# Staging slots for two of an expert's six weight units, copied home by GpSimd

### What does this kernel compute?

```python
def moe_ffn(h, router_w, router_b, w1, b1, w2, b2):
    logits = h @ router_w + router_b
    top_vals, top_idx = lax.top_k(logits, TOP_K)          # 4 of 32
    gates = jax.nn.softmax(top_vals, axis=-1)
    ...                                                    # tokens sorted by expert, padded to blocks of 64
    def expert_block(args):
        xe, e = args                                       # 64 x 1024
        hid = xe @ w1[e] + b1[e]                           # w1[e]: 1024 x 2048
        gate = jnp.minimum(hid[:, :D_EXPERT], SWIGLU_LIMIT)
        up = jnp.clip(hid[:, D_EXPERT:], -SWIGLU_LIMIT, SWIGLU_LIMIT)
        act = gate * jax.nn.sigmoid(SWIGLU_ALPHA * gate) * (up + 1.0)
        return act @ w2[e] + b2[e]                         # w2[e]: 1024 x 1024
    yb = lax.map(expert_block, (xb, block_e)).reshape(rows, d) * row_gate[:, None]
    return jnp.zeros((n + 1, d), h.dtype).at[row_tok].add(yb)[:n]
```

### What was edited?

Three more slots are added (6, 7 and 8) in space that the front used, and the buffers around the loop are laid out anew. Units 4 and 5 of every expert but the first are loaded into slots 6 and 7, first in the expert's order (last in the order for the last expert); GpSimd copies each to slots 4 and 5 in eight pieces of 512 columns once TensorE has used those, and then gathers. In a further block of the same expert the source is the slot itself. Staged units of the next expert wait for that copy. Units 4 and 5 of the second expert are loaded before the routing tables are ready; for this, expert 1 always comes second. VectorE's move of the gathered columns stands later in its loop. The embedding weights go to slot 8 and the gate weights to slots 6 and 7. Some loads and waits of the front move with the buffers.

```diff
-              ("later", np.arange(P)[:, None] % NE > 0)
+              ("later", np.arange(P)[:, None] % NE > 1)
...
-        slot_at = [region(UNIT) for _ in range(6)]
+        ring_at = [region(UNIT) for _ in range(6)]
+        hT_at = region(KD * TOK)
+        qkv_at = region(FT * TOK)
+        u_at = region(KD * TOK)
+        ring_at += [hT_at + UNIT * i for i in range(3)]
+        slot_at = [ring_at[4], ring_at[5], ring_at[0], ring_at[1], ring_at[2], ring_at[3]]
...
+        wp = view(ring_at[8], 2, D)
+        gate_halves = [view(ring_at[6 + c], KD, 512) for c in range(2)]
+        STAGED = (4, 5)
...
+            for u in STAGED:
+                sp.wait_ge(landed[uslot[u]], 16 * (before[uslot[u]] + 1))
+                load(2 + u, u, unit_src(1, u))
             sp.wait_ge(sem("tables_ready"), 1)
+            through = blocks_through(96)
+            for u in range(4):
+                sp.wait_ge(used[uslot[u]], through)
+                load(u, u, unit_src(1, u))
...
-            with sp.Fori(0, NE - 1) as e:
-                for u in range(6):
-                    s = uslot[u]
-                    sp.wait_ge(used[s], through)
+            def expert_weights(place, order):
+                two_before, one_before = blocks_through(place + 94), blocks_through(place + 95)
+                for u in order:
+                    if u in STAGED:
+                        sp.wait_ge(homed[u - 4], two_before + 1)
+                    else:
+                        sp.wait_ge(used[uslot[u]], one_before)
                     src = w1[bass.ds(expert * 4 + u, 1)] if u < 4 else w2[bass.ds(expert * 2 + u - 4, 1)]
-                    sp.dma_start(unit_dst(u), src.rearrange("a p k n -> p (a k) n")).then_inc(landed[s], 16)
+                    load(2 + u if u in STAGED else u, u, src.rearrange("a p k n -> p (a k) n"))
+            with sp.Fori(2, NE - 1) as place:
+                expert_weights(place, (4, 5, 0, 1, 2, 3))
+            expert_weights(NE - 1, range(6))
...
-            with pool.Fori(0, nb) as b:
-                pool.wait_ge(sem("list_ready"), b + 1)
-                pool.wait_ge(sem("xselT_ready"), b + 1)
+            def gather(b):
+                pool.wait_ge(sem("list_ready"), b)
+                pool.wait_ge(sem("xselT_ready"), b)
...
+            for u in STAGED:
+                pool.wait_ge(landed[uslot[u]], 16 * (before[uslot[u]] + 1))
+                pool.sem_inc(homed[u - 4])
+            gather(1)
+            with pool.Fori(1, nb) as b:
+                at = pool.value_load(tab[0:1, bass.ds(b, 1)], min_val=0, max_val=NE - 1)
+                pool.reg_mov(moved_by, (pool.snap(place_before, min_val=0, max_val=NE - 1) + at & 1) * (2 * UNIT))
+                pool.reg_mov(place_before, at)
+                source = pool.snap(moved_by, min_val=0, max_val=2 * UNIT)
+                for u in STAGED:
+                    pool.wait_ge(used[uslot[u]], b)
+                    pool.wait_ge(landed[uslot[u]], at * 16 + 16 * (before[uslot[u]] + 1))
+                    pool.sem_inc(sem("gather_begun"))
+                    for c in range(ring_at[u], ring_at[u] + UNIT, 512):
+                        m = pool.tensor_copy(arena[:, c:c + 512], arena[:, bass.ds(source + c, 512)])
+                    m.then_inc(homed[u - 4], 1)
+                gather(b + 1)
...
                 for u in range(4, 6):
-                    pe.wait_ge(landed[s], e * 16 + 16 * (before[s] + 1))
+                    pe.wait_ge(homed[u - 4], b + 1)
...
             with dve.Fori(0, nb) as b:
...
                 STT(a_sb, u_sb, 1.0, s_sb, ALU.add, ALU.mult).then_inc(sem("act_ready"), 1)
-                dve.wait_ge(sem("xg_ready"), b + 1)
-                dve.tensor_copy(xselT, xg).then_inc(sem("xselT_ready"), 1)
-                take_list(b + 2)
...
                 dve.tensor_reduce(gate_col, gated, AX.X, ALU.add).then_inc(sem("gate_col_ready"), 1)
+                dve.wait_ge(sem("xg_ready"), b + 1)
+                dve.tensor_copy(xselT, xg).then_inc(sem("xselT_ready"), 1)
+                take_list(b + 2)
```

More of the change, by code:

```diff
@@ L100, in sem @@
             return sems[name]
-        arena_words = 53000
+        arena_words = 53192
         arena = ctx.enter_context(nc.sbuf_tensor("arena", [P, arena_words], F32))
@@ L122, in hybrid_layer @@
         UNIT = 4096
-        slot_at = [region(UNIT) for _ in range(6)]
+        ring_at = [region(UNIT) for _ in range(6)]
[3 more added lines that the diff above has]
+        ring_at += [hT_at + UNIT * i for i in range(3)]
+        after_ring = ring_at[8] + UNIT
+        spare_at = region(460)
+        slot_at = [ring_at[4], ring_at[5], ring_at[0], ring_at[1], ring_at[2], ring_at[3]]
         FRONT_SLOTS = 2
@@ L236, in hybrid_layer @@
         dng = colsT[:, 120:121]
[L239 to L257, removed]
@@ L292, in hybrid_layer, with within, take @@
-        Ebc = moe(P // 2).bitcast(BF16)
-        g_sb, u_sb, s_sb, a_sb = moe(512), moe(512), moe(512), moe(512)
-        actT = moe(4, P)
+        def within(at, end):
+            top = [at]
+            def take(*dims):
+                n = int(np.prod(dims))
+                v = view(top[0], *dims) if len(dims) > 1 else arena[:, top[0]:top[0] + n]
+                top[0] += n
+                assert top[0] <= end, (top[0], end)
+                return v
+            return take
+        h2T = view(gate_at, KD, TOK)
@@ new lines, in hybrid_layer @@
+        h2 = view(v_at, 3, D)
+        b12 = arena[:, v_at:v_at + 2 * D]
+        b12c = arena[:, v_at + 2 * D:v_at + 3 * D].bitcast(BF16)
+        b12s = arena[:, big_at + D:big_at + 2 * D].bitcast(BF16)
+        ptok = view(big_at + 2 * D, 3, PLE)
+        rw = view(big_at + 2 * D + 3 * PLE, KD, NE)
+        rbias = small(NE)
+        cnt = rows_in[:, 0:32]
+        keys = rows_in[:, 32:64]
+        routing = within(ring_at[8], after_ring)
+        logit = routing(3, NE)
+        top8 = routing(3, 8)
@@ new lines, in hybrid_layer @@
+        idx8 = routing(3, 8)
+        idxf = routing(3, 8)
+        gates = routing(3, 8)
+        gsum = routing(3)
+        mask = routing(3, NE)
+        gmat = routing(3, NE)
+        pos = routing(3, NE)
+        etmp = routing(3, NE)
+        chosen = routing(3 * TOPK * NE)
+        chosen_g = routing(3 * TOPK * NE)
+        logitT = routing(TOK)
+        Psel1 = routing(3, SLOTS)
+        xsel = routing(512)
+        kept = within(after_ring, spare_at + 460)
+        pT = kept(2, TOK)
+        gmT = kept(TOK)
@@ new lines, in hybrid_layer @@
+        token_ids = small(2).bitcast(BF16)
+        gate_col = small(1)
+        early = within(big_at, big_at + D)
+        posT = early(TOK)
+        PgT = early(TOK // 2).bitcast(BF16)
+        early(32)
+        xselT = early(KD, SLOTS)
+        later = within(v_at, v_at + 3 * D)
+        not_after = later(NE)
+        place = later(NE)
+        Eb = later(SLOTS)
+        Eb3 = later(SLOTS // 2).bitcast(BF16)
+        Eb3f = later(SLOTS)
+        posb = later(3, SLOTS)
+        tab = later(160).bitcast(I32)
@@ new lines, in hybrid_layer @@
+        Psel = later(3, SLOTS // 2).bitcast(BF16)
+        gated = later(TOK)
+        row_rest = later(TOK)
+        Ebc = later(P // 2).bitcast(BF16)
+        token_list = later(SLOTS).bitcast(I32)
+        xg = later(KD, SLOTS)
+        y_parts = [later(256).bitcast(BF16) for _ in range(3)]
+        looped = within(x_at, x_at + 3 * D)
+        g_sb, u_sb, s_sb, a_sb = looped(512), looped(512), looped(512), looped(512)
+        actT = looped(4, P)
+        y_rest = looped(512)
+        tail_sig = [view(ring_at[8] + 3 * D + 512 * i, 512) for i in range(2)]
@@ L295, in hybrid_layer @@
+        ple_moved = view(big_at + 512, 512)[0:64]
         xsel_by_k = xsel.rearrange("s (h m k) -> s h k m", h=2, k=2)
@@ L297, in hybrid_layer @@
         h2_by_k = h2.rearrange("s t (u p k) -> s t u k p", u=4, k=2)
[L298 to L302, removed]
         fng = view(region(D), D)
-        ptok = view(v_at + 2 * D, 3, PLE)
-        b2 = view(x_at, D)
-        pT = moe(2, TOK)
+        wp = view(ring_at[8], 2, D)
+        b2 = view(ring_at[8] + 2 * D, D)
+        gate_halves = [view(ring_at[6 + c], KD, 512) for c in range(2)]
+        STAGED = (4, 5)
         h3T = h2T
@@ L355, in hybrid_layer @@
         landed = [sem(f"weights_landed{s}") for s in range(6)]
+        homed = [sem(f"weights_home{u}") for u in range(2)]
         used = [sem(f"weights_used{s}") for s in range(6)]
@@ L456, in _ @@
             sp.wait_ge(sem("stored"), 16)
-            sp.dma_start(rw.rearrange("p (u k) e -> p u (k e)", k=2), t["router_w"][0].rearrange("(u p k) e -> p u (k e)", p=P, k=2)).then_inc(sem("router_in"), 16)
             sp.dma_start(rbias, t["router_b"].broadcast_to([P, NE])).then_inc(sem("router_in"), 16)
             sp.dma_start(g2_by_k.rearrange("p (u k) -> p u k", k=2), t["norm2_g"][0].rearrange("(u p k) -> p u k", p=P, k=2)).then_inc(sem("router_in"), 16)
+            for i in range(3):
```

(104 more changed lines are left out.)

42 lines of the change are left out of this document (1 added, 41 removed).

### Where does the old version spend its time?

The page is one execution under the profiler, slowest core; times in us unless marked ns, Lnnn a source line. Parts: engine busy times, 40 slices in busy tenths (PEclk is TensorE's granted clock), DMA queues, the critical chain, the costliest instruction groups (busy, mean ns, idle before and its releaser), DMA issues.

```text
span 1590.2 us, 25123 instructions
## 1 busy us (share of the span) xinstructions
PE 1491.1 (94%) x8022; PEld 690.3 (43%) x8023; DVE 515.5 (32%) x1106; ACT 298.9 (19%) x492; POOL 409.3 (26%) x2384
## 2 busy tenths in 40 slices
PE   7999999999999999989899988999998899999898
PEld 5677776676676533222233322223332233322233
DVE  4665323234562452212222221222222222322233
ACT  3224222132410211101111110111111111111123
POOL 1321202012101224422424232333333233423300
PEclk9999999999999999999999999999999999999999
DMA  5234221225584859999969999979999988999971
GB/s 181 103 112 140 95 79 54 85 76 177 184 259 154 324 222 429 428 429 429 429 288 429 429 428 429 428 302 430 429 429 429 428 356 375 429 429 429 428 272 34
DMA packets 72034, 477.64 MB, mean 300 GB/s; under 512 B 7530, under 2 KB 18339, under 8 KB 47331
## 3 DMA queue, kind: packets, MB, share of 16 engines
q1 hardware_dynamic: 68982, 466.99, 71.8%
q0 software_dynamic: 2480, 8.98, 2.0%
q10 hardware_dynamic: 528, 1.05, 0.2%
HBM read 470.12 MB, written 6.62 MB: 300 GB/s over the span
## 4 chain that ended last, share of the span: by engine, by line
PE 61%; DMA 33%; DVE 3%; ACT 2%; issue 1%; POOL 0%; SPq 0%; DVEq 0%; ACTq 0%; POOLq 0%
PE ps L662 59%; DMA arena<-in_moe_w 32%; PE ps L1121 1%; DMA arena<-in_w_in 1%; DVE arena L1651 1%; DMA arena<-in_state_delta 1%; DVE arena L1568 0%; DVE arena L1648 0%; ACT arena L1313 0%; DVE arena L1713 0%; DMA arena<-in_x_prompt 0%; PE ps L855 0%; DVE arena L1652 0%; PE ps L795 0%; PE ps L1183 0%
## 5 line engine op out<-in xcount | busy, mean ns | idle before, releaser
L662 PE MATMUL ps<-arena 128*64 128x512 f32 (+11 forms) x7678 | 1447.0, 461 | 82.2 <-DMA arena<-in_moe_w 72.3
L662 PEld LDWEIGHTS ps<-arena 128*64 128x64 f32 (+7 forms) x7678 | 648.4, 144 | 870.4 <-issue 555.0
L652 POOL COPY arena<-arena 128x8 f32 x2240 | 317.5, 207 | 657.1 <-issue 657.1
L1933 DVE TENSOR_SCALAR arena<-ps 128x512 f32<-128x512 f32 x35 | 24.2, 692 | 377.6 <-PE ps L662 377.6
L1439 ACT ACTIVATE arena<-arena 128x512 f32<-128x512 f32 x35 | 22.0, 630 | 418.6 <-DVE arena L1933 418.6
L1444 ACT ACTIVATE arena<-ps,arena 128x512 bf16<-128x512 f32 x35 | 24.0, 687 | 271.4 <-PE ps L662 263.3
L1952 DVE SCALAR_TENSOR_TENSOR arena<-ps,arena 128x512 f32<-128x512 f32 x35 | 26.3, 752 | 115.8 <-ACT arena L1444 115.8
L1947 DVE SCALAR_TENSOR_TENSOR arena<-ps,arena 128x320 f32<-128x320 f32 x35 | 17.2, 491 | 109.6 <-PE ps L662 109.5
L1439 ACT ACT_TABLE_LOAD x35 | 44.9, 1283 | 10.3 <-DVEq L1911 9.7
L1441 ACT ACTIVATE arena<-ps 128x512 f32<-128x512 f32 x35 | 20.9, 597 | 104.4 <-PE ps L1121 104.4
L587 POOL TENSOR_TENSOR arena<-arena 128x1024 f32<-128x1024 f32 (+1 forms) x3 | 6.0, 1990 | 118.8 <-ACT arena L1334 118.8
(11 more groups left out here) (287 smaller groups left out, 648.3 us busy)
## 6 DMA issues: line engine op xcount, KB each, us to landing
arena<-in_moe_w SPq DMA_DIRECT2D x192, 2048.0 KB, 23.1
arena<-in_w_in SPq DMA_DIRECT2D x15, 2048.0 KB, 10.9
arena<-in_state_delta POOLq DMA_DIRECT2D x16, 512.0 KB, 6.5
arena<-in_w_proj_a SPq DMA_DIRECT2D x2, 2048.0 KB, 11.4
out_sd_s<-arena SPq DMA_DIRECT2D x8, 512.0 KB, 5.7
arena<-in_w_proj_b SPq DMA_DIRECT2D x2, 2048.0 KB, 10.8
arena<-in_w_out SPq DMA_DIRECT2D x2, 2048.0 KB, 8.1
arena<-in_ple_gate_w SPq DMA_DIRECT2D x2, 2048.0 KB, 26.9
```

What stands on the lines that cost most here:

```text
L652: m = pool.tensor_copy(xg[:, :, s0 + i:s0 + i + 1], h2T[:, :, bass.ds(token, 1)])
L662: return pe.matmul(out, lhsT, rhs, start=first, stop=last, skip_group_check=True)
L1933: TS(g_sb, ps[:, GATE_B, :], LIMIT, None, ALU.min).then_inc(sem("glu_gate_ready"), 1)
```

### How long did it take before?

| what | value |
|---|---|
| time, median of 3 (1593.5 to 1594.64) | 1594.42 us |
| profiled execution: its time, its span | 1592.04 us, 1590.2 us |
| busy: PE, DVE, ACT, POOL | 94%, 32%, 19%, 26% |
| in_moe_w transfers | 192 of 2048.0 KB |
| GB/s, slices 14 to 21 of 40 (39.8 us each) | 324 222 429 428 429 429 429 288 |
| GB/s, slices 22 to 38 | 429 429 428 429 428 302 430 429 429 429 428 356 375 429 429 429 428 |
| pause between the issues of expert 0 and of the next expert | 543.8 to 574.1 us |
| two transposes (L1121) one block apart, with no wait for a transfer between | 809.28 and 834.26 us |
| TensorE waiting for in_moe_w | 72.3 us, 59 times, longest 1.3 us |
| chain that ended last | PE 61%, DMA 33% |

### What did the forecast say?

The weight stream was taken to pace the expert loop, 29.1 us for six units against TensorE's 25.0. 1594.4 + 11.5 (new stops) + 2 (end) gave 1608 us, set at 1607 as some hides; range 1594 to 1622.

### What happened to the run time?

Change in run time: +1.1%.

The changed kernel took 1613.82 us (1613.43 to 1615.5, 4 runs), the kernel before 1594.53 us: a ratio of 1.0109, 95% interval 1.0086 to 1.0132. Timed again beside the kernel before, it took 1613.21 against 1595.74 us, 1.0101 (1.0067 to 1.0136).

The account below looks back on a forecast made before the run.

Parts of the forecast that it names:

- The predicted stop: Weight stream after a second block: unit 4's staging slot frees at 845.2, four units delivered by 842.3, a 2.9 us stop.
- Staging doesn't shorten the old stop: Stream stop of about 12 us at an expert's second block: stays, since unit 0 waits for the same event.
- the units loaded ahead: Two units loaded before the loop: 9.7 us of stream, of which TensorE can cash only 4.1, at the last expert.
- The end gives it back: Kernel's end: VectorE waits for the last gather ahead of the last output; 2 us lost, and the 4.1 us too.
- The rival with dear copies: GpSimd's copies take twice the estimate: 30 us a block, kernel over 1630 us; no separate chance given.
- The faster rival: New stops hide behind queued transfers and the last expert keeps its 4.1 us: about 1590 us; chance of faster 0.16.
- stop at the loop's start: Loop's start, where GpSimd gathers first: one new stream stop like the 2.9 us ones behind second blocks.
- three second blocks: Weight stream after each of three second blocks: a new 2.9 us stop waiting for the staging slot.
- last expert and end: Last expert and kernel's end: the 4.1 us gain is lost and the late last gather adds 2 us.

Follow-up runs that it names:

- one piece only: Changed kernel, but GpSimd copies only the first 512 columns of each unit instead of eight pieces (units 4 and 5 mostly wrong): 1596.26 us, 0.9978 of the kernel before.

### Why was the prediction right?

The prediction said 1607 us, range 1594 to 1622, slower with 0.74. Measured were 1613.8 us, 1.1% slower. Its mechanism was the cause, but two sizes were off: the loss behind the second blocks came out at 14.2 us instead of 8.6, and at the end a gain and a loss cancel where it had 2 us of loss.

**The main cause: the staging slot comes back too late.** An expert's weights are six units; units 4 and 5 land in staging slots, and GpSimd copies them to the home slots from which TensorE reads them. With the units of the next expert ordered 4, 5, 0 to 3, the stream needs the staging slot of unit 4 four units after an expert's second block has let it go on, and the slot is free only once TensorE has used the home slot and GpSimd has copied 4096 columns into it. That made new stops of the stream of 3.0, 3.0 and 2.9 us behind the second blocks and one of 4.4 to 4.9 us (by the windows counted) at the loop's start, where GpSimd does its first gather ahead of the first copies. TensorE's waits for weights in the loop rose from 72.3 to 84.6 us, and it waits there for nothing else, slowed VectorE included. The proof is the kernel in which the "home" signal was given after one piece of 512 columns and GpSimd then, in place of the other seven, made as many copies within free space (it leaves seven eighths of each unit uncopied): it keeps 544 copies of 512 columns and saves 15.8 of 948.4 us in the loop, where the kernel before takes 935.3. The predicted stop was built of 5.1 us until unit 4 is used, 4.3 for its copy and 1.5 for the reissue, against four units in the stream; in the trace the first two are 5.5 and 4.8 us, and traffic is back about 1 us after the copy.

**Staging doesn't shorten the old stop.** When an expert has a second block, the stream stops because unit 0 of the next expert waits until that block has used its slot. The prediction argued that in the 9.7 us after unit 3 either this expert's units 4 and 5 land or the next one's, and that unit 0 waits for the same event either way. These old stops were 13.0, 11.6 and 11.7 us before and 11.7, 12.5 and 13.3 us after; the part of each without any traffic was 10.2 us before and 10.1 after. More slots give no lead when the units put into them only change places with others in the order, and the one that everything waits for still waits for the same slot.

**What the units loaded ahead are worth.** Two units are 9.7 us of stream, and the prediction let TensorE cash 4.1 us of them, at the last expert, down to its own pace. The last step fell from 29.4 to 24.9 us: 4.5 us. The 0.4 us between them is the pace of the stream: the prediction took 433 GB/s and 29.1 us for six units, and the steps of the loop are 29.4 us, as 429 GB/s give. With the early signal the whole loop was 2.7 us shorter than before the change, and 3.5 us shorter with one piece only. So that is all the staging could have brought here.

**The end gives it back.** VectorE's move of the gathered columns now stands ahead of the last output and waits for a gather that waits for the last landing and both copies. The prediction counted 2 us on top of losing the 4.1, that is 6.1. Measured: TensorE stood 3.1 us, and the stretch from the last transposes to the end grew by 4.9 us; without that one gather it is 70.8 us, as the 70.6 of before. The extra over the wait is TensorE at half clock in the matmuls behind it (0.52 and 0.62 granted from 1552 to 1556 us). With one piece per unit the gather comes earlier, and 1.06 us of the wait stays: that much comes from the gather standing behind the last landing, and not from the length of the copies. The gain of 4.5 and the loss of 4.9 cancel.

**The rival with dear copies** (twice the estimate, GpSimd at 30 us a block, over 1630 us) didn't come: a copy takes 0.60 us by its spacing, against an estimate of 0.5 to 0.55, a unit 4.8 us against 4.3. **The faster rival** wanted the new stops hidden behind queued transfers and the last expert's gain kept. It fails on the measured stops; the gain came in the loop, 4.5 us, and the end took it back.

**The terms that were mis-sized.** The sum forecast 13.5 us (11.5 for four stops of 2.9, which make 11.6, and 2); the medians differ by 19.3 us and the two profiled spans, which the table splits, by 21.4.

| term (us) | forecast | measured |
|---|---|---|
| stop at the loop's start | 2.9 | 3.4 (loop's lag by its fourth block) |
| three second blocks | 8.6 | 14.2 |
| last expert and end | +2.0 | -4.5 + 4.9 = +0.4 |
| ahead of the loop | 0 | 3.4, not the change's |

The largest miss is the second blocks: "a new stop of 2.9 us, three times" is right as a stop (3.0), but each cost the loop 4.2 to 5.3 us. In the second pair of profiles the three together cost 12.5 us. Of the 5.3 us beyond the three new stops (14.2 less 8.9), about 1.2 is the old stops being longer in sum (37.5 against 36.3 us; 38.1 against 37.0 in the second pair). The rest, about 1.4 us a block, was not pinned to an instruction. It goes too when the signal is early, since that kernel falls only 0.3 us behind the kernel before at each second block, so it belongs to the late signal. The bytes moved say where it shows: over these 27 blocks the windows outside the stops carry 427.6 GB/s instead of 428.5, about 1.5 us in all, and by the end of them 0.6 of a unit more, 2.9 us of stream, has been moved for the same work. Why TensorE is that much further behind what has been moved stays open.

The 3.4 us ahead of the loop were not forecast and are not the change's. They go with TensorE at 1.2 instead of 2.4 GHz between 135 and 143 us and between 562 and 566 us, which the first profile of the kernel before doesn't have. A second profile of the same kernel has both stretches and reaches the loop at 588.9 instead of 584.3 us. They differ from one execution to the next, which is luck for any forecast. Without them the change costs 13.1 + 4.9 = 18.0 us by the profiles, near the 17.5 us by which the medians differ in the second comparison. The Trainium skill, page "TensorE: Matmul & The Clock Gate", section "What's actually happening", says that the number of slow matmuls at a kernel's start differs from run to run; here the clock of the middle of the kernel did so as well.

**The layout and the moved loads** cost little that shows: the kernel with one piece per unit has them all and is at 0.9978 of the kernel before. Up to the last step, which gains 4.4 us, its loop is 0.8 us behind the kernel before.

### What carries over to other kernels?

A staging buffer helps only if its slot is free before the stream comes round to it: add up the last use of the home slot, the copy and the issue, and compare that with the order of the transfers at the moment at which the consumer is furthest behind, not in the steady state. Before adding slots, ask which event ends the stop; if it is the same with them, they buy only what is loaded ahead once, and the consumer can cash that only down to its own pace. And if an engine with a queue in order gets a wait for work that is needed one block later, look at the last round, where no later block exists.

### What did the runs show of the hardware?

GpSimd's f32 copies of 128 x 512 follow each other every 0.60 us, 1.16 ns an element with the dispatch in it; the cast of 32 x 2048 columns that the estimate came from has 0.92 ns.

While such copies run, some instructions of VectorE get slower and others do not. The 64-column TENSOR_SCALAR with one SBUF input went from 239 to 585 ns on average and the bf16 subtraction of two SBUF tiles from 726 to 1075 ns; the scaling that reads PSUM and SBUF stayed at 750 ns (752 before). With one copy in eight left the means were back at 239 and 692 ns. The Trainium skill, page "SBUF — State Buffer", section "Who interferes with whom", says that a VectorE instruction with two SBUF inputs contends with a GpSimd instruction that reads SBUF, that in a two-port mode, which a copy or a TENSOR_SCALAR can enter, the one that issues first holds the shared ports for its whole instruction, and that one with at most one SBUF input outside these modes doesn't contend. The trace agrees on the subtraction and the scaling; that the 64-column instruction was in such a mode is not shown, only that it got slower. VectorE's busy time rose by 77 us in all, yet TensorE never waited for it in the loop, and with the traffic kept and the signal early the loop was only 0.8 us longer than without the traffic: a slowed engine that isn't the one waited for costs next to nothing.

A wait of TensorE can cost more than its length: behind the 3.1 us at the end the granted clock was halved, and the same 30 matmuls took 7.61 us, against 6.01 us in the kernel with one piece per unit, whose wait there was 1.06 us and whose clock stayed full. It need not come: behind the two waits that follow the last combination, of 1.14 and 0.88 us, the same sixteen matmuls took 5.13 us at half clock before the change, 5.26 us after it and 3.65 us at full clock with one piece.
